# Two column blocks of a down projection as seven block products instead of eight

## The diff under test

In groups 0, 1, 3, 4, 6, 7 and 9 the first two column blocks are computed as before. The other two form one 2 x 2 block product: two blocks of 128 frames, two pairs of hidden tiles, two blocks of 512 columns. Its eight block products of six matmuls become seven, with four sums of weight blocks (128 x 1024 each) and four sums of hidden values (128 x 256 each). While the up projection of the next group runs, four weight blocks are loaded once more into their own buffer, summed by VectorE, and split by ScalarE and VectorE, as are the sums of hidden values. The results of the seven products are added to `xk` by eight additions instead of four; the last products go on accumulating in banks that have been added once already, so each of them waits for the addition of the bank's earlier content. One weight chunk is half as large. The second convolution's buffer moves to another tile. Parts left out, and branches that `DENSE = True` never takes, are marked by dots.

```diff
+PAIRED = (0, 1, 3, 4, 6, 7, 9)
...
 CHUNKS = K_FFN + NG * GROUP_CHUNKS
+HALF_CHUNKS = [GROUP_CHUNKS * g + 8 + 8 + 3 for g in PAIRED]
...
+        pair_raw = z_flat[:, :].rearrange("p (i w) -> p i w", i=4)
+        pair_lo = o_split[:, :, :].rearrange("p (i a) t -> p i (a t)", i=4)
+        pair_hi = a_split[:, :, :].rearrange("p (i a) t -> p i (a t)", i=4)
+        sum_raw = gv[:, 0, :].rearrange("p (i a t) -> p i a t", i=4, a=2)
+        sum_lo = gv_upper[:, 0, :].rearrange("p (i a t) -> p i a t", i=4, a=2)
+        sum_hi = gv_lower[:, 0, :].rearrange("p (i a t) -> p i a t", i=4, a=2)
+        kept = gv[:, 1, 0:2 * T].rearrange("p (a t) -> p a t", a=2)
...
+            if (k - K_FFN) in HALF_CHUNKS:
+                return HALF_W
             return WORDS
+
+        def plain_of(g):
+            return (0, 1) if g in PAIRED else (0, 1, 2, 3)
+
+        def halves_before(g):
+            return 2 + sum(len(plain_of(n)) for n in range(g))
+
+        def product_of(g, f):
+            return kept if g in PAIRED and f == 0 else yu
...
+                        if DENSE and g - 1 in PAIRED and f == 0 and side == 1:
+                            pair_block(l, g - 1, 0)
+                            pair_block(l, g - 1, 2)
+                        if DENSE and g - 1 in PAIRED and f == 1 and side == 0:
+                            pair_block(l, g - 1, 3)
+                            pair_block(l, g - 1, 1)
+
+            def pair_block(l, g, i):
+                n = PAIRED.index(g)
+                if i == 0 and (l > 0 or n > 0):
+                    sp.wait_ge(pair_done.sem, pair_done.at(l, 5 * n))
+                tile, cols = g * GROUP + 2 * (i % 2), slice(1024 + 512 * (i // 2), 1536 + 512 * (i // 2))
+                sp.dma_start(pair_raw[:, i, :].rearrange("p (a b) -> p a b", a=2),
+                             w_down[l, :, tile:tile + 2, cols]).then_inc(pair_landed.sem, 16)
 
             def down(l, g, k, u):
                 for q in range(4):
+                    if g in PAIRED and q == 3:
+                        load(l, k + q, (2, 512), w_down[l, :, g * GROUP + 2:g * GROUP + 4, 1536:2048])
+                        continue
                     load(l, k + q, (4, 512), w_down[l, :, g * GROUP:g * GROUP + GROUP, 512 * q:512 * q + 512])
...
             def mid_round(l, g, f):
...
-                act.activation(mid[:, m:m + 2, 0:T], yu, ACT.Copy).then_inc(mid_high.sem, 1)
+
+            def pair_upper(l, g, i):
+                n = PAIRED.index(g)
+                act.wait_ge(pair_summed.sem, pair_summed.at(l, 8 * n + SUMS_AT + 4))
+                act.activation(pair_hi[:, i, :], pair_raw[:, i, :], ACT.Copy).then_inc(pair_high.sem, 1)
+
+            def tokens_upper(l, g):
+                n = PAIRED.index(g)
+                act.wait_ge(pair_summed.sem, pair_summed.at(l, 8 * n + TOKENS_AT + 4))
+                act.activation(gv_lower[:, 0, :], gv[:, 0, :], ACT.Copy).then_inc(pair_high.sem, 1)
...
+                    if DENSE and g - 1 in PAIRED and s == 2:
+                        tokens_upper(l, g - 1)
+                    if DENSE and g - 1 in PAIRED and s in (5, 6):
+                        pair_upper(l, g - 1, 2 * s - 10)
+                        pair_upper(l, g - 1, 2 * s - 9)
                     split(l, k + s + 2)
...
+            def pair_sum(l, g, i):
+                n = 8 * PAIRED.index(g)
+                if i == 0:
+                    dve.wait_ge(pair_landed.sem, pair_landed.at(l, 8 * n + 64))
+                elif i >= 2:
+                    dve.wait_ge(pair_summed.sem, pair_summed.at(l, n + SUMS_AT + (1, 3)[i - 2]))
+                to, x, y = ((0, 2, 0), (2, 3, 2), (3, 3, 0), (1, 3, 1))[i]
+                dve.tensor_tensor(pair_raw[:, to, :], pair_raw[:, x, :], pair_raw[:, y, :], ALU.subtract).then_inc(pair_summed.sem, 1)
+
+            def token_sums(l, g):
+                n = 8 * PAIRED.index(g) + TOKENS_AT
+                first, second = product_of(g, 0), product_of(g, 1)
+                dve.wait_ge(product_done.sem, product_done.at(l * NG + g, 2))
+                dve.tensor_tensor(sum_raw[:, 0, :, :], first[:, :, P:T], second[:, :, P:T], ALU.add).then_inc(pair_summed.sem, 1)
+                dve.tensor_tensor(sum_raw[:, 2, :, :], first[:, :, 0:P], first[:, :, P:T], ALU.subtract).then_inc(pair_summed.sem, 1)
+                dve.wait_ge(pair_summed.sem, pair_summed.at(l, n + 1))
+                dve.tensor_tensor(sum_raw[:, 1, :, :], sum_raw[:, 0, :, :], first[:, :, 0:P], ALU.subtract).then_inc(pair_summed.sem, 1)
+                dve.wait_ge(pair_summed.sem, pair_summed.at(l, n + 3))
+                dve.tensor_tensor(sum_raw[:, 3, :, :], second[:, :, 0:P], sum_raw[:, 1, :, :], ALU.subtract).then_inc(pair_summed.sem, 1)
+
+            def pair_lower(l, g, i):
+                dve.wait_ge(pair_high.sem, pair_high.at(l, 5 * PAIRED.index(g) + SUMS_AT // 4 + i + 1))
+                dve.tensor_tensor(pair_lo[:, i, :], pair_raw[:, i, :], pair_hi[:, i, :].bitcast(F32), ALU.subtract).then_inc(pair_low.sem, 1)
+
+            def tokens_lower(l, g):
+                dve.wait_ge(pair_high.sem, pair_high.at(l, 5 * PAIRED.index(g) + TOKENS_AT + 1))
+                dve.tensor_tensor(gv_upper[:, 0, :], gv[:, 0, :], gv_lower[:, 0, :].bitcast(F32), ALU.subtract).then_inc(pair_low.sem, 1)
+
+            def add_pair(l, g, k, u):
+                n = 5 * PAIRED.index(g)
+                upper, lower = slice(1024, 1536), slice(1536, 2048)
+
+                def add(b, cols, bank, op=ALU.add):
+                    return dve.tensor_tensor(xk[:, b, cols], xk[:, b, cols], bank, op)
+
+                b_bank, c_bank = bank2(u)[:, 0, :], bank2(u)[:, 1, :]
+                a_bank, d_bank = bank2(u + 1)[:, 0, :], bank2(u + 1)[:, 1, :]
+                dve.wait_ge(pair_done.sem, pair_done.at(l, n + 1))
+                add(0, upper, a_bank).then_inc(pair_added.sem, 1)
+                dve.wait_ge(pair_done.sem, pair_done.at(l, n + 2))
+                add(1, lower, b_bank).then_inc(pair_added.sem, 1)
+                split(l, k + 2)
+                dve.wait_ge(slot_free, done(l, k))
+                dve.wait_ge(pair_added.sem, pair_added.at(l, n + 1))
+                add(0, upper, c_bank).then_inc(pair_added.sem, 1)
+                dve.wait_ge(pair_done.sem, pair_done.at(l, n + 3))
+                add(0, lower, a_bank).then_inc(pair_added.sem, 1)
+                dve.wait_ge(pair_done.sem, pair_done.at(l, n + 4))
+                add(1, upper, d_bank, ALU.subtract).then_inc(pair_added.sem, 1)
+                dve.wait_ge(slot_free, done(l, k + 1))
+                dve.wait_ge(pair_added.sem, pair_added.at(l, n + 4))
+                add(0, lower, b_bank).then_inc(unit_free.sem, 1)
+                split(l, k + 3)
+                dve.wait_ge(pair_done.sem, pair_done.at(l, n + 5))
+                dve.wait_ge(pair_added.sem, pair_added.at(l, n + 5))
+                add(1, upper, a_bank)
+                add(1, lower, a_bank).then_inc(unit_free.sem, 1)
...
+                    if DENSE and g - 1 in PAIRED:
+                        if s == 1:
+                            token_sums(l, g - 1)
+                        if s == 3:
+                            tokens_lower(l, g - 1)
+                        if s in (3, 4):
+                            pair_sum(l, g - 1, 2 * s - 6)
+                            pair_sum(l, g - 1, 2 * s - 5)
+                        if s in (6, 7):
+                            pair_lower(l, g - 1, 2 * s - 12)
                     split(l, k + s + 2)
+                    if DENSE and g - 1 in PAIRED and s in (6, 7):
+                        pair_lower(l, g - 1, 2 * s - 11)
...
+                if g in PAIRED:
+                    add_pair(l, g, k + 2, u + 2)
...
+            def pair_products(l, g, k, u):
+                n = PAIRED.index(g)
+
+                def mid_block(i, j):
+                    def at(a, part):
+                        return mid[:, GROUP * (g % 2) + 2 * j + a, part * T + i * P:part * T + (i + 1) * P]
+                    return at
+
+                def token_sum(i):
+                    def at(a, part):
+                        return (sum_hi, sum_lo)[part][:, i, a, :]
+                    return at
+
+                def chunk_block(w, i):
+                    def at(a, part):
+                        return w[part][:, HALF_W * i + 512 * a:HALF_W * i + 512 * a + 512]
+                    return at
+
+                def weight_sum(i):
+                    def at(a, part):
+                        return (pair_hi, pair_lo)[part][:, i, 512 * a:512 * a + 512]
+                    return at
+
+                def block_product(bank, x, w, first):
+                    for a in range(2):
+                        pe.matmul(bank, x(a, 0), w(a, 0), start=first and a == 0, stop=False, skip_group_check=True)
+                        pe.matmul(bank, x(a, 1), w(a, 0), start=False, stop=False, skip_group_check=True)
```

(91 more changed lines are left out.)

## The computation

```python
D_MODEL, SEQ, DEPTH, D_FF = 2048, 256, 2, 5632
for l in range(DEPTH):
    ...
    h = rms_norm(x, ffn_norm[l])
    u = causal_dwconv(h @ w_up[l], conv_w[l], conv_b[l])   # width 3 along the frames
    gate, up = u[..., :D_FF], u[..., D_FF:]
    x = x + (jax.nn.silu(gate) * up) @ w_down[l]           # [256, 5632] @ [5632, 2048]
```

## The kernel as it stood

| | |
|---|---|
| median of 3 runs | 2127.34 us (2125.47 to 2622.09) |
| the profiled execution's own time | 2125.23 us |
| its span | 2123.4 us |
| TensorE, matmuls | 2117.8 us busy, 100% of the span |
| TensorE, weight loads | 1819.0 us, 86% |
| VectorE | 1535.8 us, 72% |
| ScalarE | 1015.2 us, 48% |
| hardware DMA queue | 389.86 MB, 56.2% of 16 engines |
| chain that ended last | TensorE 98% of the span |
| granted TensorE clock | 1.00 |

### Profiler output for the unedited kernel

The page is one execution under the profiler, slowest core; times in us unless marked ns, Lnnn a source line. Parts: engine busy times, 40 slices in busy tenths (PEclk is TensorE's granted clock), DMA queues, the critical chain, the costliest instruction groups (busy, mean ns, idle before and its releaser), DMA issues.

```text
span 2123.4 us, 26767 instructions
## 1 busy us (share of the span) xinstructions
PE 2117.8 (100%) x11150; PEld 1819.0 (86%) x11150; DVE 1535.8 (72%) x1870; ACT 1015.2 (48%) x1125; POOL 20.1 (1%) x28
## 2 busy tenths in 40 slices
PE   9999999999999999999999999999999999999999
PEld 8888788888888888888888888888888888888887
DVE  6766767877777777777757667678777877778776
ACT  6874645444443443434457655554443444434442
POOL 1000000000000000000001000000000000000000
PEclk9999999999999999999999999999999999999999
DMA  8554455555655555556565544555555556555564
GB/s 251 179 174 139 159 182 183 193 191 186 198 184 193 192 185 198 186 191 194 183 181 169 179 139 159 182 186 188 196 184 196 190 187 198 184 194 192 185 198 159
DMA packets 298844, 391.98 MB, mean 185 GB/s; under 512 B 11408, under 2 KB 209860, under 8 KB 298724
## 3 DMA queue, kind: packets, MB, share of 16 engines
q1 hardware_dynamic: 298036, 389.86, 56.2%
q0 software_dynamic: 512, 0.34, 0.1%
q10 hardware_dynamic: 176, 0.07, 0.0%
HBM read 388.15 MB, written 2.10 MB: 184 GB/s over the span
## 4 chain that ended last, share of the span: by engine, by line
PE 98%; DVE 0%; ACT 0%; issue 0%
PE X L1665 15%; PE G L1665 15%; PE G L1536 12%; PE G L1538 12%; PE G L1537 12%; PE X L1672 8%; PE G L1672 8%; PE X L1538 4%; PE X L1537 4%; PE X L1536 4%; PE G L1801 1%; PE X L1801 1%; PE X L1900 0%; PE X L1647 0%; PE G L1805 0%; PE X L1805 0%
## 5 line engine op out<-in xcount | busy, mean ns | idle before, releaser
L972 DVE TENSOR_TENSOR lo<-raw,hi 128x2048 fp32r<-128x2048 f32 (+1 forms) x369 | 836.3, 2267 | 271.3 <-ACT hi L611 265.4
L611 ACT ACTIVATE hi<-raw 128x2048 fp32r<-128x2048 f32 (+1 forms) x369 | 698.4, 1894 | 603.6 <-PE G L1538 282.5
L1665 PE MATMUL G<-hx,hi 128*128 128x512 f32 x1408 | 336.2, 391 | 0.0
L1665 PE MATMUL X<-hx,hi 128*128 128x512 f32 x1408 | 335.9, 391 | 0.0
L1665 PEld LDWEIGHTS G<-hx,hi 128*128 128x128 f32 x1408 | 260.0, 188 | 51.2
L1665 PEld LDWEIGHTS X<-hx,hi 128*128 128x128 f32 x1408 | 258.7, 188 | 50.1
L1672 PEld LDWEIGHTS X<-hx,lo 128*128 128x128 f32 x1408 | 180.5, 191 | 6.9
L1672 PEld LDWEIGHTS G<-hx,lo 128*128 128x128 f32 x1408 | 180.5, 191 | 6.9
L1672 PE MATMUL X<-hx,lo 128*128 128x256 f32 x1408 | 182.6, 283 | 0.0
L1672 PE MATMUL G<-hx,lo 128*128 128x256 f32 x1408 | 182.6, 283 | 0.0
L1536 PE MATMUL G<-hi,mid 128*128 128x512 f32 (+2 forms) x452 | 173.0, 383 | 0.0
(11 more groups left out here) (304 smaller groups left out, 2395.1 us busy)
## 6 DMA issues: line engine op xcount, KB each, us to landing
raw<-in_w_up SPq DMA_DIRECT2D x176, 1024.0 KB, 5.1
raw<-in_w_down SPq DMA_DIRECT2D x88, 1024.0 KB, 5.0
raw<-in_w_in SPq DMA_DIRECT2D x53, 1024.0 KB, 5.2
raw<-in_w_out SPq DMA_DIRECT2D x32, 1024.0 KB, 5.0
raw<-in_w_uq SPq DMA_DIRECT2D x8, 768.0 KB, 4.6
raw<-in_w_in SPq DMA_DIRECT2D x8, 640.0 KB, 4.2
raw<-in_w_ukv SPq DMA_DIRECT2D x4, 1024.0 KB, 5.2
raw<-in_w_in SPq DMA_DIRECT2D x4, 512.0 KB, 6.1
```

Of the source, the lines that this page charges most:

```text
L611: act.activation(hi[:, k % SLOTS, 0:n], raw[:, at, 0:n], ACT.Copy).then_inc(hi_ready, 1)
L972: dve.tensor_tensor(lo[:, at, 0:n], raw[:, at, 0:n], hi[:, k % SLOTS, 0:n].bitcast(F32), ALU.subtract).then_inc(lo_ready, 1)
L1665: pe.matmul(bank2(un)[:, i, :], w_hi[:, at:at + P], hx[:, tile, :], start=tile == 0, stop=False)
```

## On the chip

Run time went up by 0.74%.

The changed kernel takes 2141.79 us, the median of 4 runs (2141.4 to 2143.2), against 2126.53 us before: ratio 1.0074, 95% interval 1.0061 to 1.0087. It is slower by 0.7%, inside the range of the prediction and above its likeliest time. One of the four runs before was a slow one (2622.09 us) and is left out of the ratio; the medians differ by 15.3 us, and the ratio makes it 15.7 us (13 to 18.5).

What follows compares the result with a forecast made beforehand. TensorE was taken to bound the kernel. Saving 1.4 us against about 2 us of waits per changed group gave some 9 us lost over 14 groups; the forecast was no change, 2131 us, 8 times in 10 between 2108 and 2154 us.

Steps and rivals of the forecast that it cites:

- the range of the prediction: Whole kernel: 8 times in 10 between 2108 and 2154 us; chance of staying within 2% put at 0.91.
- its likeliest time: Whole kernel: forecast of no change, 2131 us.
- The saving: Down projection's last two column blocks: 6 of 48 matmuls removed, 1.4 us per changed group, 19 us for 14 groups.
- VectorE's price: VectorE per changed group: sums, lower parts and additions add about 13 us, making 62 of 65 us in a turn.
- half a split: VectorE's cost unit for each weight sum and lower part; a whole split of 2048 elements takes 2.28 us.
- Where it becomes late: Up projection: VectorE has some 47 us of work in 44.5 us, so it runs late towards the end.
- The two waits: Down projection, third chunk's split and first bank-freeing addition: TensorE waits about 2 us per changed group.
- the forecast's own ends: Down projection: third chunk's split ends near 11.1 us, needed at 10.9; first bank-freeing addition near 16.8, wanted at 15.3.
- The rate: VectorE's lateness: an error of 1 us, by estimate, moves the result by 14 us either way.
- The sum: All changed groups: 2 us of waits against 1.4 us saved, 14 x 0.6 us, some 9 us lost.
- The stated time: Whole kernel: 2131 us, forecast as no change.
- case of a clear slowdown: Up projection: lateness grows to 4 us of waits per group, 14 x 2.7 us, 2165 us; slower by over 2%: 0.06.

## Looking back

### Why the prediction was right in the mechanism and short in the sum

**The main cause.** The change loses more in waits of TensorE for VectorE than it saves in matmuls: read from the trace, some 33 us against 19. With VectorE's sums of weight blocks and their lower parts cut from 1024 columns to 8, and every load, product, addition and reused bank kept, the kernel took 2106.62 us, 18.7 us under the kernel before. So the seven products bring what 84 saved matmuls at 0.227 us are worth (19 us), and the preparation on VectorE turns that into a loss of 15.3 us.

**The saving.** It was put at 1.4 us for a changed group and 19 us in all. That held, as the same run shows.

**VectorE's price.** It was put at about 13 us for a changed group, 62 of 65 us in a turn. VectorE's busy time rose by 172 us, 12.3 us for each of 14 groups, and in one whole turn it has 62.06 of 66.86 us. A subtraction of 128 x 1024 takes 1.22 us by itself and lets the next start 1.13 us later; the forecast used half a split, 1.14 us. The Trainium skill, "VectorE: DVE Perf Modes", section "The TRN2 errata — SBUF-src ops pay a fixed extra latency per instruction", gives (N + 151) / 0.96 ns for a float32 `tensor_tensor` addition, which it found to hold at N = 512 and 2048. That makes 1224 ns for N = 1024, an estimate from its formula; the trace agrees, with a mean of 1218 ns for these subtractions.

**Where it becomes late.** The forecast was that VectorE, with the new work in its queue, runs late by the end of the up projection. It had the last convolution end 9 us into the down projection instead of 4.8 us, VectorE's split of the third weight chunk end at 11.1 us, and the first addition that frees a bank end at 16.8 us. In the trace the split starts at 9.25 us and ends at 11.5 us, and the addition lets TensorE go on at 16.9 us (713.08 - 696.16). This step held to 0.4 us: it follows from adding up VectorE's queue in program order, operation by operation.

**The two waits.** They were put at 2 us for a changed group. One group read in full loses 0.85 us before the third chunk and 1.18 us before the fourth product. The 2 us did not follow from the forecast's own ends: these give 0.2 us for the first wait and 1.5 us for both together (16.8 - 15.3), since the first only takes its part out of the second. That the total came out so near is in part luck: TensorE would want the addition at 15.0 us (66 matmuls at 0.227 us) and not at 15.3, and it loses another 0.1 us after each wait. That the lateness of the queue, and not the banks that go on accumulating, makes them was shown twice. With all preparation done but the eight plain products kept, the waits for the third chunk stayed (11.0 us of idle time in 14 waits, against 10.8) and the kernel took 2144.52 us, 19.2 us over before. And with VectorE's preparation cut, the first addition waited 0.67 us for TensorE, the other way round.

**The rate.** The prediction said that 1 us of VectorE's lateness is worth 14 us. With one subtraction of 1.1 us per changed group cut, the time fell to 2126.20 us, +0.9 us instead of +15.3: 14 us. That is nearly the 15.4 us that 14 x 1.1 us make: 1.1 us out of some 62 us of VectorE's work in a turn decides whether the change loses or breaks even.

**What was mis-sized.** The sum said 9 us lost, and 15.3 were measured. The term that was short is the waits. The forecast had 14 x 2 us = 28 us, from one steady turn. Read from the distances between starts, the 28 waits in the products cost 30 us: in the first changed group of each layer the wait for the third chunk has 1.2 us of idle time, and in four other groups 0.7 to 1.2 us, not about 0.6. And three waits inside up projections, for the split of a coming chunk, were not counted at all: 3.1 us; they are gone when VectorE's work on the weight sums is cut. 33 - 19 = 14 us lost; about 1 us stays unplaced, and 14 us lies within the measured interval (13 to 18.5 us). The stated time, 2131 us, was lower still than the sum: 2127.3 + 9 is 2136 us, and the forecast names no term for the 5 us between. (Its case of a clear slowdown, 14 x 2.7 us, should read 14 x 2.6: 4 us less 1.4.)

**The loads.** The prediction left out the four extra blocks that each changed group loads. With these loads cut to an eighth and VectorE's work kept, the kernel took 2137.33 us, ratio 1.0057 (1.0042 to 1.0072) against 1.0074 (1.0061 to 1.0087). They may add 3 to 4 us, mostly in the waits for the third chunk (7.8 us of idle time instead of 10.8), though the intervals overlap. In the changed kernel VectorE sat idle for these blocks before its first weight sum in four groups, 2.4 us in all, and in just these groups the wait for the third chunk is longer than in the eight steady ones.

### What to carry to other kernels

Fewer matmuls pay only if the engine that prepares their operands has room at the place where the preparation stands, and an average hides this: VectorE was at 72% of the whole span before the change, yet in the turn that was read its queue at the end of the up projection had about 4 us of slack (the third chunk's split began 4.8 us into the down projection, took 2.3 us, and was wanted at 10.9 us). Add up the in-order queue from one deadline of TensorE to the next, with the new operations at their places, and compare each end with the time at which TensorE wants the result. Once the queue is late, a further microsecond in it is paid nearly in full, once per group: here 14 us for 14 times 1.1 us.

### What the runs showed of the hardware

A wait of TensorE costs more than its idle time in the trace: with a listed idle time of 0.61 us the starts were 0.85 us later than in a steady stream, 0.16 us of the difference because a matmul's modelled duration (0.39 us) is longer than the distance of starts (0.23 us), and 0.08 us because the next matmul starts 0.31 us after the first. The granted TensorE clock of the changed kernel stayed at 1.00 (2.4 GHz) in spite of these waits.
